# Encoder block on eight cores: early ring slots kept in the ring, one transposed table, and q's first unit pair inside the last step of the u stage

**Profile.** One profiled execution on the slowest core, in us unless ns is written; L12 is line 12 of the kernel. 1 busy time (PEld: TensorE's weight loads), 2 busy tenths in 40 slices (PEclk: granted clock), 3 DMA queues, 4 the chain that ended last, 5 costly groups with the idle time before them and its releaser, 6 DMA issues.

```text
span 735.1 us, 7262 instructions; the slowest of 8 cores (726.8 to 735.1 us)
## 1 busy us (share of the span) xinstructions
PE 584.9 (80%) x2999; PEld 267.7 (36%) x2999; DVE 200.3 (27%) x415; ACT 107.0 (15%) x191; POOL 22.9 (3%) x35
## 2 busy tenths in 40 slices
PE   9999999999969488998986676666676675757575
PEld 7788846635424222332222222222222222212122
DVE  4987411599999511010000000000000000000002
ACT  5554431333130000010100000000000000000001
POOL 0000002042010000000000000000000000000000
PEclk9999999999988678888879999999999999999999
DMA  8999989999999999999999999999999999999981
GB/s 218 292 267 348 332 292 323 338 340 338 341 331 341 335 326 340 344 341 342 331 343 340 346 341 333 340 341 338 342 331 340 340 346 342 323 343 342 341 258 45
DMA packets 45328, 236.62 MB, mean 322 GB/s; under 512 B 6480, under 2 KB 15824, under 8 KB 18544
## 3 DMA queue, kind: packets, MB, share of 16 engines
q1 hardware_dynamic: 44224, 233.85, 95.0%
q10 hardware_dynamic: 864, 1.72, 0.8%
q0 software_dynamic: 208, 0.59, 0.4%
HBM read 235.56 MB, written 0.52 MB: 321 GB/s over the span
## 4 chain that ended last, share of the span: by engine, by line
DMA 50%; PE 33%; DVE 13%; SPq 1%; issue 1%; ACT 1%; DVEq 0%
DMA ring<-w_U 29%; DMA ring<-w_d 19%; PE acc L982 19%; PE side L918 5%; DVE tmp L145 3%; PE turn L918 3%; PE acc L918 3%; DVE own L146 2%; DMA w_raw<-w_u 2%; DVE own L148 2%; PE turn L1141 1%; PE side L1074 1%; DVE power L329 1%; DVE b_tmp L330 1%; PE side L1060 1%
## 5 line engine op out<-in xcount | busy, mean ns | idle before, releaser
L982 PE MATMUL acc<-ring,xg 128*64 128x512 f32 x1024 | 254.4, 644 | 73.7 <-DMA ring<-w_U 73.1
L982 PEld LDWEIGHTS acc<-ring,xg 128*64 128x64 f32 x1024 | 81.8, 146 | 227.6 <-issue 226.4
L982 PE MATMUL acc<-ring,m_t 128*64 128x512 f32 x352 | 88.3, 647 | 42.0 <-DMA ring<-w_d 40.5
L886 DVE SCALAR_TENSOR_TENSOR s_c<-s_b,turn 128x256 f32<-128x256 f32 x11 | 4.6, 421 | 237.4 <-ACT s_b L607 237.4
L982 PEld LDWEIGHTS acc<-ring,m_t 128*64 128x64 f32 x352 | 29.8, 147 | 99.2 <-issue 97.5
L891 DVE TENSOR_TENSOR x<-x,turn 128x512 f32<-128x512 f32 x2 | 1.4, 688 | 129.5 <-PE turn L1141 129.5
L982 PE MATMUL acc<-ring,mrg 128*64 128x512 f32 x128 | 34.1, 700 | 1.5 <-DVE mrg L876 1.5
L530 ACT ACTIVATE g_sb<-acc 128x512 f32<-128x512 f32 x9 | 5.4, 595 | 189.8 <-PE acc L982 189.8
L530 ACT ACTIVATE g_sb<-acc,col 128x512 f32<-128x512 f32 x11 | 7.6, 687 | 172.4 <-PE acc L982 170.9
L658 DVE TENSOR_TENSOR w_low<-w_raw,wk_hi 128x1024 fp32r<-128x1024 f32 x16 | 19.6, 1226 | 18.5 <-ACT wk_hi L481 16.4
L918 PE MATMUL side<-wk_hi,xk_hi 128*128 128x512 f32 x64 | 20.2, 392 | 0.6 <-ACT wk_hi L481 0.5
(11 more groups left out here) (203 smaller groups left out, 526.7 us busy)
## 6 DMA issues: line engine op xcount, KB each, us to landing
ring<-w_G SPq DMA_DIRECT2D x44, 1024.0 KB, 33.6
ring<-w_U SPq DMA_DIRECT2D x44, 1024.0 KB, 34.1
ring<-w_d SPq DMA_DIRECT2D x42, 1024.0 KB, 34.0
ring<-w_g SPq DMA_DIRECT2D x32, 1024.0 KB, 12.2
ring<-w_o SPq DMA_DIRECT2D x16, 1024.0 KB, 24.8
ring<-w_q SPq DMA_DIRECT2D x8, 1024.0 KB, 19.3
ring<-w_b SPq DMA_DIRECT2D x8, 1024.0 KB, 17.9
ring<-w_a SPq DMA_DIRECT2D x8, 1024.0 KB, 19.0
```

The lines of the kernel that those rows point to most:

```text
L982: ins = mm(acc[nb % 2][rows, :], still[job[0]][:, k, :], k_tiles(ring[PLACE[u]], NB)[:, j, :], start=k == 0, stop=k == kt - 1)
```

**Starting point.**

| what | value |
|---|---|
| median of 3 runs | 743.06 us (738.57 to 760.41) |
| the profiled execution's own time | 736.85 us |
| its span on the slowest core (core 3) | 735.1 us |
| spans of the eight cores | 726.8 to 735.1 us |
| TensorE matmul busy | 584.9 us (80%) |
| VectorE busy | 200.3 us (27%) |
| ScalarE busy | 107.0 us (15%) |
| moved by DMA | 236.62 MB, mean 322 GB/s |
| chain that ended last | DMA 50%, TensorE 33%, VectorE 13% |

**Reference program.**

```python
h = rms_norm(x, norm1_g); proj = h @ w_in            # x: 512 x 2048
u, q, k, v, gate_a, gate_b = split(proj)             # 1024, 1024, 128, 128, 2048, 2048
y_a = s5_mixer(u, lam, log_dt, b, c, d_skip, w_glu, b_glu)   # 64 groups of 16 channels, 64 complex states
y_b = sink_window_attention(q, k, v, sinks)          # 16 heads of 64, 2 KV heads, window 128
merged = sigmoid(gate_a) * (y_a @ w_a) + sigmoid(gate_b) * (y_b @ w_b)
x = x + merged @ w_o
h2 = rms_norm(x, norm2_g)
x = x + (silu(h2 @ w_gate) * (h2 @ w_up)) @ w_down   # D_FF = 5632
return rms_norm(x, normf_g)
# s5_mixer: h_t = a h_{t-1} + B u_t (complex, per group); y = Re(C h) + d u; z = gelu(y); z * sigmoid(z @ w_glu + b_glu)
```

**Change tried.** The buffers that lay in slots 0 and 8 from the start are moved: the transposed table of the state-space past, two buffers before, is one, at 152.5 KB, where u_own lies until it has been transposed; so `u_turn` comes ahead of `kv`. `gate_t` takes slot 1 after unit 17, the second half's `own` takes slot 5 after unit 21, and the small buffers of y and attention lie outside of the ring. In q0 the first pair of units (one step of `stream`, 16 matmuls) is issued after the fourth of eight tiles in the last k of the u stage. ScalarE copies two u tiles out before the square root, in place of one, and VectorE scales both.

```diff
-ORDER = ["q0:0-4", "kv", "tab0", "g0:0-1", "turn q0", "past0", "tab1", "g0:1-2", "past1", "tab2", "g0:2-3", "past2", "tab3",
-         "g0:3-4", "past3", "u_turn", "b_turn", "power1", "g1:0-1", "turn g0", "bu0", "bu1", "g1:1-2", "bu2", "bu3",
+ORDER = ["q0:0-1", "q0:1-4", "u_turn", "kv", "tab0", "g0:0-1", "turn q0", "past0", "tab1", "g0:1-2", "past1", "tab2", "g0:2-3", "past2", "tab3",
+         "g0:3-4", "past3", "b_turn", "power1", "g1:0-1", "turn g0", "bu0", "bu1", "g1:1-2", "bu2", "bu3",
...
-LENT = (0, 8, 17)
+LENT = (17, 21)
...
-for _step, _ring, _slots in (("scores", 13, (18,)), ("l0:0-1", 14, (8, 16)), ("l0:1-2", 16, (17,)), ("a1:0-1", 17, (0,)),
-                             ("turn o0", 18, (2,))):
+for _step, _ring, _slots in (("scores", 14, (18,)), ("l0:0-1", 15, (5, 16)), ("l0:1-2", 17, (17,)), ("turn o0", 18, (1,))):
     GROWS[BEGUN[_step] + _ring] = _slots
...
-        own = [at("own0", [P, L, MO, 2 * HP], 64), at("own1", [P, L, MO, 2 * HP], 144.5)]
+        own = [at("own0", [P, L, MO, 2 * HP], 144.5), at("own1", [P, L, MO, 2 * HP], 40)]
...
-        v_t = [at(f"v_t{i}", [P, GT, 2, P], kb) for i, kb in enumerate((0, 4))]
-        gate_t = at("gate_t", [P, 2 * KT, TOK], 16)
+        v_t = at("v_t", [P, GT, 2, P], 152.5)
+        gate_t = at("gate_t", [P, 2 * KT, TOK], 8)
...
-        y_v = at("y_v", [P, HT, TOK], 0)
-        g_v = at("g_v", [P, HT, TOK], 2)
-        yb = at("yb", [P, HT, TOK], 4)
-        zz = at("zz", [P, HT, TOK], 6)
+        y_v = at("y_v", [P, HT, TOK], 182.5)
+        g_v = at("g_v", [P, HT, TOK], 184.5)
+        yb = at("yb", [P, HT, TOK], 152.5)
+        zz = at("zz", [P, HT, TOK], 154.5)
...
                 elif u >= FIRST and p == 17:
 
                     sp.wait_ge(units_done, last_unit("g3"))
                     sp.wait_ge(past_ready, HT)
-                elif u >= FIRST and p == 0:
-
-                    sp.wait_ge(units_done, last_unit("l0"))
-                    sp.wait_ge(ya_ready, 1)
-                elif u >= FIRST and p == 2:
+                    sp.wait_ge(zz_ready, 1)
+                elif u >= FIRST and p == 1:
...
-            act.wait_ge(tile_done, 1)
-            run(u_past[0][:, TILES[0][0], :], u_bank[0][:, :], ACT.Copy).then_inc(u_out, 1)
+            for i in range(2):
+                act.wait_ge(tile_done, i + 1)
+                run(u_past[0][:, TILES[i][0], :], u_bank[i][:, :], ACT.Copy).then_inc(u_out, 1)
...
-                    if ct >= 2:
-
-                        act.wait_ge(past_done, ct - 1)
+                    if ct == 0:
+
+                        act.wait_ge(ut_done, 1)
+                    else:
+
+                        act.wait_ge(past_done, ct)
...
+                            ins.then_inc(ssq_done, 1)
+                            pe.wait_ge(xg_ready, KT)
+                            stream("q0", 0, 1)
...
-            for step in ORDER:
+            for step in ORDER[1:]:
```

More of the change, by code:

```diff
@@ L356, in load @@
                     sp.wait_ge(past_seen, HT)
-                elif u >= FIRST and p in (8, 16):
+                elif u >= FIRST and p in (5, 16):
                     sp.wait_ge(y_done, 2)
@@ L503, in _ @@
             for i, (j, n) in enumerate(TILES):
-                if i == 0:
+                if i < 2:
                     continue
@@ L552, in _ @@
                     ct = int(step[-1])
-                    if ct >= 2:
-                        act.wait_ge(past_done, ct - 1)
+                    if ct == 0:
+                        act.wait_ge(ut_done, 1)
+                    else:
+                        act.wait_ge(past_done, ct)
                     for i in range(2):
                         act.wait_ge(tab_done, 2 * ct + i + 1)
-                        run(v_t[ct % 2][:, 2 * i:2 * i + 2].rearrange("p g r n -> p (g r n)"), side[1 + i][:, :], ACT.Copy
+                        run(v_t[:, 2 * i:2 * i + 2].rearrange("p g r n -> p (g r n)"), side[1 + i][:, :], ACT.Copy
                             ).then_inc(tab_ready, 1)
@@ L698, in _ @@
             v.tensor_scalar(rs[:, P + 6:P + 7], rs[:, P + 5:P + 6], HD ** -0.5, None, ALU.mult).then_inc(rs_ready, 1)
[L699 to L702, removed]
+            dve.wait_ge(u_out, 2)
+            for j, n in TILES[0:2]:
+                v.tensor_scalar(u_past[n][:, j, :], u_past[n][:, j, :], rs[:, P + j:P + j + 1], None, ALU.mult
+                                ).then_inc(u_scaled, 1)
             def turned_block(job):
@@ L918, in u_part, with stream @@
                 return mm(u_bank[i][:, :], x, w, start=start, stop=stop)
+            def stream(job, i0, i1):
+                nb, kt = BLOCK[job], DEPTH_OF[job[0]]
+                if i0 == 0:
+                    pe.wait_ge(*fed[job[0]])
+                    if nb >= 2:
+                        pe.wait_ge(g_ready, nb - 1)
+                    else:
+                        pe.wait_ge(u_out, 2 + nb)
+                for i in range(i0, i1):
+                    us = [INDEX[job, i, e] for e in range(2)]
+                    for u in us:
+                        pe.wait_ge(*arrived(u))
+                    for j in range(UK):
+                        k = UK * i + j
+                        for e, u in enumerate(us):
+                            if us[1] == len(UNITS) - 1 and j:
+                                pe.wait_ge(last_here[e][j - 1], 16)
+                            rows = slice(64 * e, 64 * e + 64)
+                            ins = mm(acc[nb % 2][rows, :], still[job[0]][:, k, :], k_tiles(ring[PLACE[u]], NB)[:, j, :],
+                                     start=k == 0, stop=k == kt - 1)
+                    ins.then_inc(units_done, 2)
             pe.wait_ge(ones_ready, 1)
@@ L1067, in _ @@
                     pe.wait_ge(u_out, 4 if ct < 4 else 8)
-                    pe.wait_ge(u_scaled, 1)
+                    pe.wait_ge(u_scaled, 2)
                     out_ = take(3, past_seen, ct + 1)
@@ L1073, in _ @@
                                 n0, c0 = NS * (2 * g + r), P * (ct % 4) + 32 * g + GC * h
-                                ins = mm(out_[64 * h:64 * h + 64, n0:n0 + QT * GC], v_t[ct % 2][:, g, r, 64 * h:64 * h + 64],
+                                ins = mm(out_[64 * h:64 * h + 64, n0:n0 + QT * GC], v_t[:, g, r, 64 * h:64 * h + 64],
                                          u_past[ct // 4][:, :, c0:c0 + GC], start=True, stop=True)
```

**Effect.** The edit cost 0.93% of the run time.

The changed kernel took 747.80 us (median of 7 executions, 745.96 to 761.02), the kernel before, measured beside it, 740.82 us (7 executions). The ratio is 1.0093, 95% interval 1.0074 to 1.0112: slower by 7 us, where 740 us was forecast. The profiled execution took 745.96 us, the shortest of the seven, though its two dies lie far enough apart (medians 740.4 and 732.8 us) for it to be counted as a slow run and left out of the ratio.

The account below looks back on a forecast made before the run. Delivery of the weights was taken to bound the kernel, so only dry transfers count. Minus about 2.3 us from the dip, plus a little for disturbed order, on 743.06 us gave 740 us, range 735 to 745 us.

Parts of the forecast that it names:

- that the transfers stay full once the dip at 100 us is past: Behind the dip, including the wait for y products ending at 248.6 us: transfers not dry, 3 us more reserve worth nothing.
- the way that it named to the slow side: Around 250 us: new waits delay freeing of slots until transfers run dry, 5 us lost, 748 us; no separate chance given.
- The dip around 100 us: Transfers wait for q0 to free slots: 0.91 MB or 2.7 us lacking; the earlier pair wins back 2 to 2.5 us.
- The rest of the change: Deeper ring until y is done: worth nothing; single table's waits and u_turn's under a microsecond ahead of kv: off the path.

Follow-up runs that it names:

- third measurement: The unaltered change against the kernel before, on the chip of the column-sums and zero-matmul runs: 730.41 us, ratio 0.9989 (0.9971 to 1.0008).
- three later occasions: The follow-up runs on three chips, each against the kernel before measured on the same chip: 732.15, 732.11 and 731.53 us for that kernel.
- second measurement: The unaltered change against the kernel before, on another chip beside the pair after the sixth tile: 728.30 us, ratio 0.9932 (0.9895 to 0.9969).

**Why the prediction was wrong.**

**Main cause.** The changed kernel took 7 us more than the kernel before (ratio 1.0093). In its profiled execution that is because TensorE of cores 0 and 1 was granted 0.81 of its clock from about 99 us to beyond 200 us, where every core of the kernel before has 1.00 until 200 us. A streamed matmul took 698 ns on core 1 against 592 ns on core 4, the y products (the matmuls of the state-space output) began at 265.6 us against 247.4 us, slots of the ring came free late (the last load of w_g was issued at 186.0 us against 171.6), and the transfers of core 1 fell to 234 to 284 GB/s between 150 and 180 us, where core 4 had 332 to 344. On core 1 that is (340 - 258) x 30 KB, 2.5 MB or 7 us, and some 2 us more at 300 GB/s from 180 to 200 us. The two cores ended at 744 us and the median of the other six at 734 us. The low clock costs by when it comes: cores 6 and 7 had the same mean clock as cores 0 and 1 (0.87) but their low stretches behind 200 us, with transfers at 336 to 338 GB/s from 300 us on, and ended at 734 and 736 us. Of the other six executions only spans and mean clocks are on record. In five, one pair of neighbouring cores or more with a mean clock of 0.83 to 0.88 ended at 741 to 747 us, in the sixth a pair at 0.81 ended at 752 and 759 us. That fits the same cause, but when their clocks fell is not shown.

**That a slower TensorE is enough was shown.** With 42.6 us of matmuls on zeros added to the changed kernel between 100 and 240 us, at a clock of 1.00, transfers fell to 170 to 235 GB/s from 150 to 200 us on core 3 and the time rose by 33.8 us: all but 8.8 us of it. The same allowance taken from the 18.2 us by which core 1 lagged leaves 9.4 us, and 10 us were measured between it and the other cores.

**That the change's own work is not slow was shown too.** Unaltered, on two other occasions with the clock at 1.00 from 102 to 200 us, it took 728.3 us against 732.1 (ratio 0.9932, 0.9895 to 0.9969) and 730.4 against 731.5 (0.9989, 0.9971 to 1.0008).

**The step that failed first: that the transfers stay full once the dip at 100 us is past.** The forecast was minus 2.3 us, 740 us. It counted only the microseconds in which transfers run dry, and the loss on core 1 is of that kind. But it took them for full everywhere behind the dip, because they were in the kernel before, and its sum had no term for a TensorE that frees the slots more slowly. On core 1 such a term was 9 us, more than the whole gain. By the run with the added matmuls, TensorE, busy 100% from 100 to 180 us, was ahead of need by about 9 us (an estimate, 42.6 less 33.8), and beyond that each microsecond is lost. The forecast priced no clock other than that of the profile before, and the way that it named to the slow side (waits for buffers that would run the transfers dry near 250 us, 748 us) had nearly the time and the wrong cause: core 1 had 328 to 336 GB/s from 220 to 280 us, and 302 only from 280 to 300.

**The dip around 100 us.** Its removal was priced at 2 to 2.5 us. Mean rates of the eight cores, kernel before: 187 GB/s from 98 to 102 us, 250 from 102 to 110. In the changed kernel's first measurement: 321 and 316, so (134 x 4 + 66 x 8) KB over 340 GB/s, 3.1 us won. In its third measurement: 248 and 299, 1.9 us. The sum was right in kind and about right in size, in part by luck: it took the dip as 2.7 us from core 3, whose dip was the shallowest (295 GB/s from 98 to 102 us); by the means of all cores it was (154 x 4 + 91 x 8) KB over 341 GB/s, 3.9 us, and it was not wholly removed. That the dip is worth its full length was shown by holding the refill until q0's second pair: the dip deepened by 4.4 us and the time rose by 6.7 us, 734.2 us against 727.6 with the pair after the sixth tile and no such wait. The early pair alone, in the old layout, where it returns one slot, gained nothing (ratio 0.9997, 0.9982 to 1.0012).

**The rest of the change was priced at nothing, and is not.** With the pair put back and only layout, table, order and the deeper ring changed, the time fell by 2.6 us by the ratio (0.9964, 0.9947 to 0.9981), though the dip was no smaller than with the early pair alone (means 135 and 271 GB/s in the two stretches from 98 to 110 us, against 264 and 217). Part of it is seen from 110 to 130 us, 329 GB/s against 318 with the early pair alone: 0.6 us. The rest was not traced, and which of the four parts gives it was not tested.

**What stays open.** What sets the 0.81 off so early. The kernels differ in the first measurement by the early pair and by full transfers at 100 us, and the clock fell at 99 us, right behind the pair; but on the three later occasions neither the pair, nor the refill, nor both brought it before 200 us, nor did a fall to 0.50 on all cores with the column sums done three times. Whether it belongs to the chip of the first measurement was argued from this and not shown: which chip that was is not on record. Nor is it shown that the kernel before is free of it there: one of its executions was traced (736.85 us), its seven others took 738.6 to 760.4 us and left no clocks, and their median of 740.8 us is some 9 us above the 731.5 to 732.2 of the later occasions. So the ratio of 1.0093 holds for that occasion and was not seen again. Open too is why all eight cores moved 337 GB/s from 300 to 700 us in the profiled execution, where the kernel before had 340 and the later occasions 341: 3 of 340 over 400 us is 3.5 us, about what the dip had given, and the cores that kept 1.00 until 200 us ended at 730 to 737 us, no sooner than the 727 to 735 us of before.

**What to carry to other kernels.**

When transfers are full, ask how far ahead of need the engine that frees their buffers is: here TensorE had some 9 us to spare in 100 us, and a clock of 0.81 used up twice that. In the kernel before the same clock, on all eight cores from 224 to 240 us, left the transfers at 338 to 347 GB/s. Look at the spans and at the granted clock of each core, stretch by stretch, before any explanation by the diff, and measure a gain of half a per cent on more than one chip: this one was 1.009, 0.993 and 0.999. Take buffers back into the ring together with the work that frees them earlier: on one chip the new layout gave 2.6 us, the early pair nothing, and both together (with the pair after the sixth tile) 4.3 us, by their ratios.

**What the runs showed of the hardware.**

Two neighbouring cores, 0 and 1, were granted 0.81 from about 99 us to some 230 us, while cores 2 and 3 of their die had 1.00 from 102 to 200 us, and all eight cores of the kernel before had run at 1.00 for 200 us, with matmuls unbroken from 20 to 180 us; from 224 to 240 us these eight had 0.81 together. The Trainium skill, "TensorE: Matmul & The Clock Gate", Part 1, tells of a peak-current limiter that takes a whole die to 13/16 of the clock. The value agrees with the 0.81 of the rows, and so do the eight cores from 224 us; that a whole die goes together does not hold for cores 0 and 1 beside 2 and 3.

Matmuls of one column and a pair of units with 64 columns of weights behind them can bring the clock down to 1.2 GHz in the midst of a busy stretch: on cores 2 and 5 of the changed kernel, where the pair took 5.35 us in place of 3.65 us, on core 5 of its second measurement (0.60 from 94 to 98 us), and on every core when the small sums were done three times. It is not the rule: with the sums done once and the pair right behind them these are 3 of 40 cores, in five profiled executions. With the pair two tiles later no core showed it, in two runs.

A matmul with 32 columns of weights and 512 elements, alone in its place, took twice the time of one of the streamed ones, which come in two halves of 64 columns side by side: 3.55 us for four, where eight of the others take 3.58 us.
